# Loading weights by whole 1 MB units instead of 512 KB halves in a two-block fp32 transformer kernel on one core

## The chip, the core and the metric

The kernel runs on one core of a Trainium2 chip. The engines of the core that matter here are TensorE (PE in the profile, with its weight loads as PEld), VectorE (DVE), ScalarE (ACT) and SyncE (SP), whose queue issues nearly all the DMAs. A core has 16 DMA engines, and each DMA is spread over them. The metric is the device time of one execution in microseconds: before the change 2325.99 us, the median of 3 runs (2325.86 to 2328.1).

## The reference

Two transformer blocks, each of two layers, for 256 tokens of width 2048, all in float32. The first block has a multiscale pooling layer and a dilated attention over three groups of 16 heads; the second has a gated spatial mixer and an attention with latent keys and queries, and its norms are modulated by `silu(c) @ ada_w`. Cut to the products with weights, which are what this document is about:

```python
# first block
hdn = rmsnorm(x, norm_a[i]);  proj = hdn @ w_in_a[i]                 # 2048 x 4096
y = einsum('bsgc,gcd->bsgd', multiscale_causal_pool(u), w_grp_a[i])
x = x + (y * scale_a[i] * silu(gate)) @ w_out_a[i]
k_shared, v_shared = rope(kv_in @ w_k), kv_in @ w_v                  # 2048 x 2048 each
proj = rmsnorm(x, norm_b[i]) @ w_in_b[i]                             # 2048 x 8192: 3 groups of queries, a gate
x = x + (merged * silu(gate)) @ w_out_b[i]
# second block
def ada_mod(c, w, b):
    return (jax.nn.silu(c) @ w + b)[:, None, :]                      # 2048 x 6144, 4096 and 6144
h = rms_norm(x, norm_g[i]) * (1.0 + scale) + shift
u, v, z = jnp.split(h @ w_in, 3, axis=-1)                            # 2048 x 12288
x = x + gate * ((u * mixed * jax.nn.silu(z)) @ w_out)                # 4096 x 2048
c_kv, k_r = jnp.split(h_kv @ w_dkv, [KV_LORA_RANK], axis=-1)         # 2048 x 576
kv = rms_norm(c_kv, g_kva) @ w_ukv
c_q, z = jnp.split(h @ w_in, [Q_LORA_RANK], axis=-1)                 # 2048 x 2560
q = rms_norm(c_q, g_qa) @ w_uq
x = x + gate * ((o * jax.nn.silu(z)) @ w_out)
```

## The kernel before, in words

**Units.** The host lays all weights of the big products into 352 units, in the order in which they are used. A unit is a [128, 2048] tile of float32, 1 MB: four chunks of 128 rows of a weight by 512 of its columns. A half is the first or the second two chunks, 1024 columns, 512 KB (`HALF`). In a few products (`dkv`, `uq`) a half has only 576 or 768 columns that are used; it is padded to 1024, and the padding is loaded too.

**Precision.** Each product is made of three passes, and each weight is used as a rounded part and a rest: ACT rounds a half of `raw` into `w_hi` (line 803), DVE subtracts and rounds into `w_lo` (line 1266), and PE multiplies (line 406) x_hi by w_hi, x_hi by w_lo and x_lo by w_hi. A unit is 4 chunks by 2 token tiles by 3 passes, 24 matmuls of 512 columns; a half is 12.

**Buffers and order.** `raw`, `w_hi` and `w_lo` each have two buffers, and unit n uses number n % 2. The loop of a half h of unit n is this:

- SP loads raw(n, h) when `lo_done` tells that w_lo(n-2, h) has been made (lines 311 to 313).
- ACT makes w_hi(n, h) when the half has landed (`raw_in`) and PE is done with half h of unit n-2 (`half_used`); lines 799 to 803.
- DVE makes w_lo(n, h) when w_hi(n, h) is there (`hi_done`).
- PE uses half h, in order (`lo_done`), and counts `half_used`.

**The ada stream.** Beside the units, 258 units of 512 KB of the modulation's weights (`ada_raw`, two buffers) are loaded and worked off by DVE: `add_ada` (lines 1281 and 1283) multiplies two [128, 512] pieces by a column of silu(c) and adds them up. SP's queue has one order for both streams: the two halves of unit n+2, then one ada unit (`load_ada`, line 320), which waits for DVE's steps on the ada unit that had the buffer. DVE's program has `add_ada(m)` right ahead of the two `w_lo` of each unit. This holds from the start of the kernel to about 1670 us; behind that the units are alone.

**Stages.** In this order, by the names in the code: in_a (32 units), grp (4), out_a (16), kv (32), in_b (64, of which the first 16 have no attention beside them), out_b (16), in_v (32), in_uz (64), out_g (32), dkv (8), in_q (8), ukv (8), uq (2), z_uq (18), out_q (16). The order of work on each engine is written out by hand, with loops for what repeats; the kernel has no planner.

In this document a *pair* is two units that follow each other: the loop of a buffer comes round once a pair.

Of the kernel before, what the change touches and what calls it, by code (L numbers as in the profile page):

```python
# [56 lines left out]
HALF = CPU // 2 * NB  # L57
# [11 lines left out]
def half_of(a, n, i):  # L69

    return a[n % 2][:, i * HALF:i * HALF + CPU // 2 * width(n)]
# [123 lines left out]
def build(nc, x, units, ada_units, vectors, tables, masks, pools, rope_2, spatial, g_kr, g_qr, out):  # L195
    with ExitStack() as ctx:
        def sb(name, shape, dt=F32):
            return ctx.enter_context(nc.sbuf_tensor(name, shape, dt))

        def sem(name):  # L200
            return ctx.enter_context(nc.semaphore(name))
# [7 lines left out]
        raw = [sb(f"raw{i}", [P, CPU * NB]) for i in range(2)]  # L209
# [57 lines left out]
        x_in = [sem(f"x_in{t}") for t in range(NT)]  # L267
        tab_in, vec_in, mask_in, pool_in = (sem(n) for n in ("tab_in", "vec_in", "mask_in", "pool_in"))
        ws_in, g_in, stored = sem("ws_in"), sem("g_in"), sem("stored")
        raw_in = [[sem(f"raw_in{i}{h}") for h in range(2)] for i in range(2)]  # L270

        hi_done, lo_done, half_used = sem("hi_done"), sem("lo_done"), sem("half_used")
        bank_free = [sem(f"bank_free{i}") for i in range(2)]
# [25 lines left out]
        @block.sync  # L299
        def _(sp):  # L300
            sp.dma_start(tab[:], tables).then_inc(tab_in, 16)
            for t in range(NT):
                sp.dma_start(res[:, t, :], x[t * P:(t + 1) * P, :]).then_inc(x_in[t], 16)
            sp.dma_start(vec[:], vectors).then_inc(vec_in, 16)

            def load_unit(n0, step=0, j=0):

                src = units[n0] if isinstance(j, int) else units[bass.ds(n0 + step * j, 1)].rearrange("u p n -> (u p) n")
                for i in range(2):
                    if n0 >= 2:  # L310
                        sp.wait_ge(lo_done, 2 * (n0 - 2) + i + 1 + 2 * step * j)
                    cols = slice(i * HALF, (i + 1) * HALF)
                    sp.dma_start(raw[n0 % 2][:, cols], src[:, cols]).then_inc(raw_in[n0 % 2][i], 16)  # L313

            def load_ada(m0, step=0, j=0):

                if m0 >= 2:
                    sp.wait_ge(ada_steps, 2 * m0 - 2 + 2 * step * j)
                src = ada_units[m0] if isinstance(j, int) else ada_units[bass.ds(m0 + step * j, 1)].rearrange("u p n -> (u p) n")
                sp.dma_start(ada_raw[m0 % 2][:], src).then_inc(ada_in[m0 % 2], 16)  # L320

            for n in range(2):
                load_unit(n)
            sp.dma_start(pool_tab, pools).then_inc(pool_in, 16)
            for m in range(2):
                load_ada(m)
            with Loop(sp, UNIT0["grp"] // 2) as j:
                for i in range(2):
                    load_unit(2 + i, 2, j)
                    load_ada(2 + i, 2, j)  # L330
            n0, m0 = UNIT0["grp"] + 2, UNIT0["grp"] + 2
            for n in range(4):
                load_unit(n0 + n)

            sp.dma_start(mask[:], masks).then_inc(mask_in, 16)
            n0, pairs = n0 + 4, (ADA_UNITS - m0) // 2
            with Loop(sp, pairs) as j:
                for i in range(2):
                    load_unit(n0 + i, 2, j)
                    load_ada(m0 + i, 2, j)  # L340
            n0 += 2 * pairs

            sp.dma_start(mask[:, 0:640], rope_2).then_inc(mask_in, 16)
            with Loop(sp, (UNITS - n0) // 2) as j:
                for i in range(2):
                    load_unit(n0 + i, 2, j)
            assert (UNITS - n0) % 2 == 0

            for j in range(4):
                sp.wait_ge(res_ready, 8 + j + 1)  # L350
                sp.dma_start(out.rearrange("(t p) n -> p t n", p=P)[:, :, j * NB:(j + 1) * NB],
                             res[:, :, j * NB:(j + 1) * NB]).then_inc(stored, 16)
            sp.wait_ge(stored, 4 * 16)
# [438 lines left out]
        def _(act):  # L792
            steps = Chain(act, act_steps)

            def split_hi(n0, us=0, j=0):

                if n0 >= UNITS:
                    return
                for i in range(2):
                    act.wait_ge(raw_in[n0 % 2][i], 16 * (n0 // 2 + 1) + 8 * us * j)  # L800
                    if n0 >= 2:
                        act.wait_ge(half_used, 2 * (n0 - 2) + i + 1 + 2 * us * j)
                    act.activation(half_of(w_hi, n0, i), half_of(raw, n0, i), ACT.Copy).then_inc(hi_done, 1)  # L803

            def after(name, b, bs=0, us=0, j=0, units_of=4, skip=0):

                n0 = UNIT0[name] + b * units_of
                for q in range(skip, units_of):
                    split_hi(n0 + 2 + q, us, j)
                act.wait_ge(half_used, 2 * (n0 + units_of) + 2 * us * j)  # L810
                b0 = BLOCK0[name] + b
                return b0 % 2, [banks[2 * (b0 % 2) + t] for t in range(NT)]

            def only_split(name, b, us=0, j=0, units_of=4, skip=0):
                n0 = UNIT0[name] + b * units_of
                for q in range(skip, units_of):
                    split_hi(n0 + 2 + q, us, j)
# [77 lines left out]
            steps.wait()  # L895
            act.activation(stat[:, 2:4], stat[:, 0:2], ACT.Sqrt, scale=1.0 / D, bias=eps).then_inc(rms_ready, 1)
            split_hi(0)

            def split_turned(unit, groups):
# [1123 lines left out]
```

## Time and profile before

| | before |
|---|---|
| runs | 2325.86, 2325.99, 2328.1 us |
| the profiled execution's own time | 2322.2 us |
| its span, first to last instruction | 2320.5 us |
| mean granted TensorE clock | 0.977 |
| PE busy | 2185.0 us (94%), 10034 matmuls |
| DVE busy | 1640.5 us (71%) |
| ACT busy | 1098.5 us (47%) |
| DMA of SP's queue (q1) | 510.71 MB, 64.9% of 16 engines' span |
| issues of raw<-units | 704 of 512 KB, 5.3 us to landing (median) |
| issues of ada_raw<-ada_units | 258 of 512 KB, 6.7 us to landing (median) |

The profiled execution is 3.8 us below the median of the runs; 1.7 us of it lie outside the span. Busy time of PE is that of pipelined matmuls, so 94% says that PE has work nearly all the time, not that it is at its peak. Landing times are from the start of the issuing instruction to the last of the 16 DMA engines' signals.

### The profile page before, as it was taken

How to read it: one execution, taken by the hardware profiler on the slowest of the kernel's cores; microseconds unless marked ns; L12 is line 12 of the kernel's file. 1: busy time of each engine (PE TensorE's matmuls, PEld its weight loads, DVE VectorE, ACT ScalarE, POOL GpSimd, SP SyncE). 2: the span in 40 equal slices, each digit the busy share in tenths (PEclk: the TensorE clock that was granted, in tenths of full speed). 3: DMA queues.
4: the chain of work that ended last, by engine and by line, in shares of the span. 5: the costliest groups of instructions: out<-in, count | busy, mean ns of one | idle time of the engine just before them, and what ended most of it. 6: DMA issues, size and time to landing. Idle time of an engine off the chain costs nothing.

```text
span 2320.5 us, 32554 instructions
## 1 busy us (share of the span) xinstructions
PE 2185.0 (94%) x10034; PEld 1793.9 (77%) x10034; DVE 1640.5 (71%) x2625; ACT 1098.5 (47%) x1639; POOL 5.7 (0%) x14
## 2 busy tenths in 40 slices
PE   6999989999999999978899999999999979999998
PEld 5888768887887878756788788888877868777776
DVE  5666677777889898867677778787755575555554
ACT  5444445434444444424544445454433465867732
POOL 0000000000000000000000000000000000000000
PEclk9999989999999999979999999999999989999999
DMA  7877686878866766647588777777744537534333
GB/s 276 271 273 241 231 278 208 276 267 273 273 241 217 244 231 230 215 163 256 169 277 280 267 281 255 270 265 259 273 153 153 189 120 241 172 113 135 118 127 127
DMA packets 141688, 516.97 MB, mean 223 GB/s; under 512 B 15760, under 2 KB 15888, under 8 KB 140848
## 3 DMA queue, kind: packets, MB, share of 16 engines
q1 hardware_dynamic: 140624, 510.71, 64.9%
q10 hardware_dynamic: 544, 4.19, 0.5%
q0 software_dynamic: 448, 1.11, 0.1%
q8 instruction: 44, 0.72, 0.1%
q14 instruction: 28, 0.23, 0.0%
HBM read 511.76 MB, written 4.19 MB: 222 GB/s over the span
## 4 chain that ended last, share of the span: by engine, by line
PE 66%; DVE 13%; DMA 11%; issue 5%; ACT 4%; SPq 1%; DVEq 1%; ACTq 0%
PE bank L406 58%; DMA ada_raw<-ada_units 9%; DVE w_lo L1266 5%; DVE ada_acc L1283 2%; PE bank L424 2%; DMA raw<-units 1%; PE bank L547 1%; PE bank L450 1%; ACT w_hi L803 1%; PE bank L747 1%; PE bank L745 1%; PE bank L443 1%; SPq L313 1%; PE bank L649 1%; DVE rbuf L1389 1%
## 5 line engine op out<-in xcount | busy, mean ns | idle before, releaser
L803 ACT ACTIVATE w_hi<-raw 128x1024 fp32r<-128x1024 f32 (+1 forms) x704 | 733.9, 1050 | 968.1 <-PE bank L406 699.6
L1266 DVE TENSOR_TENSOR w_lo<-raw,w_hi 128x1024 fp32r<-128x1024 f32 (+1 forms) x704 | 827.3, 1207 | 173.1 <-ACT w_hi L803 172.6
L406 PE MATMUL bank<-w_hi,xa_hi 128*128 128x512 f32 x1952 | 780.3, 400 | 9.6 <-DVE w_lo L1266 6.2
L406 PE MATMUL bank<-w_hi,xa_lo 128*128 128x512 f32 x1952 | 763.5, 391 | 0.0
L406 PE MATMUL bank<-w_lo,xa_hi 128*128 128x512 f32 x1952 | 763.1, 391 | 0.0
L1283 DVE SCALAR_TENSOR_TENSOR ada_acc<-ada_raw,silu_c,ada_acc 128x512 f32<-128x512 f32 x451 | 338.4, 750 | 199.9 <-DMA ada_raw<-ada_units 187.8
L406 PEld LDWEIGHTS bank<-w_hi,xa_hi 128*128 128x128 f32 x1952 | 368.7, 189 | 94.2 <-issue 9.7
L406 PEld LDWEIGHTS bank<-w_hi,xa_lo 128*128 128x128 f32 x1952 | 368.2, 189 | 78.8
L406 PEld LDWEIGHTS bank<-w_lo,xa_hi 128*128 128x128 f32 x1952 | 369.0, 189 | 76.7 <-issue 2.6
L406 PE MATMUL bank<-w_hi,xb_hi 128*128 128x512 f32 (+2 forms) x864 | 341.7, 395 | 12.8 <-DVE rbuf L1410 3.7
L406 PE MATMUL bank<-w_lo,xb_hi 128*128 128x512 f32 (+2 forms) x864 | 332.8, 385 | 0.0
L406 PE MATMUL bank<-w_hi,xb_lo 128*128 128x512 f32 (+2 forms) x864 | 332.4, 385 | 0.0
L406 PEld LDWEIGHTS bank<-w_hi,xb_hi 128*128 128x128 f32 x864 | 166.5, 193 | 47.6 <-DVE w_lo L1266 6.0
L406 PEld LDWEIGHTS bank<-w_hi,xb_lo 128*128 128x128 f32 x864 | 166.0, 192 | 30.5
L406 PEld LDWEIGHTS bank<-w_lo,xb_hi 128*128 128x128 f32 x864 | 166.3, 192 | 30.0 <-issue 1.7
L424 PE MATMUL bank<-tab,side 128*128 128x128 f32 x160 | 29.6, 334 | 50.7 <-DVE side L1362 37.5
L883 ACT ACTIVATE small<-bank 128x384 f32<-128x384 f32 x32 | 15.6, 488 | 110.6 <-PE bank L456 110.6
L424 PEld LDWEIGHTS bank<-tab,side 128*128 128x128 f32 x160 | 22.8, 171 | 57.7 <-DVE side L1362 27.1
L1281 DVE TENSOR_SCALAR ada_acc<-ada_raw,silu_c 128x512 f32<-128x512 f32 x33 | 16.0, 484 | 58.8 <-DMA ada_raw<-ada_units 58.8
L547 PE MATMUL bank<-wide,side 128*128 (+2 forms) x192 | 38.9, 347 | 4.2 <-DVE small L1521 3.9
L1333 DVE TENSOR_TENSOR xb_lo<-bank,xb_hi 128x256 f32 (+1 forms) x64 | 23.3, 416 | 26.7 <-ACT xb_hi L829 26.5
L450 PE MATMUL bank<-side,tab 128*128 128x512 f32 x64 | 34.0, 638 | 8.0 <-DVE mod L1309 4.5
(191 smaller groups left out, 1336.2 us busy)
## 6 DMA issues: line engine op xcount, KB each, us to landing
raw<-units SPq DMA_DIRECT2D x704, 512.0 KB, 5.3
ada_raw<-ada_units SPq DMA_DIRECT2D x258, 512.0 KB, 6.7
res<-x SPq DMA_DIRECT2D x2, 1024.0 KB, 6.9
held<-res ACTq DMA_DIRECT2D x1, 2048.0 KB, 10.7
res<-held ACTq DMA_DIRECT2D x1, 2048.0 KB, 7.7
out<-res SPq DMA_DIRECT2D x4, 512.0 KB, 5.6
side<-spatial POOLq DMA_DIRECT2D x8, 128.0 KB, 5.8
wide<-pools SPq DMA_DIRECT2D x1, 768.0 KB, 13.0
```

The source lines that it names most:

```text
L313: sp.dma_start(raw[n0 % 2][:, cols], src[:, cols]).then_inc(raw_in[n0 % 2][i], 16)
L406: last = pe.matmul(ps[t][:, 0:cols], l, r, start=c == 0 and k == 0, stop=c == CPU * units_of - 1 and k == 2)
L424: last = pe.transpose(bank[0:n, at:at + P], src, ident)
L443: last = pe.matmul(bank[:, c:c + 1], ada_sum[:, (2 * i + c) * P:(2 * i + c + 1) * P], ones[:, 0:1], start=True, stop=True)
L450: pe.matmul(bank[:], ones, diag[d], start=True, stop=True).then_inc(small_done, 1)
L547: last = pe.matmul(bank[:, i * n:(i + 1) * n], q_t[:, 4 * g + h, t * P:(t + 1) * P], at_(keys_flat, (4 * j + h) * S, n), start=True, stop= ...
L649: last = pe.matmul(bank[:, i * S:(i + 1) * S], ws[:, i * P:(i + 1) * P], vmix[:, t, bass.ds(NB * j + i * S, S)], start=True, stop=True)
L745: pe.matmul(bank[:, at:at + n], qn_t[:, h, t * P:(t + 1) * P], at_(keys_flat, (4 * j + h) * S, n), start=True, stop=False)
L803: act.activation(half_of(w_hi, n0, i), half_of(raw, n0, i), ACT.Copy).then_inc(hi_done, 1)
L1266: dve.tensor_tensor(half_of(w_lo, n0, i), half_of(raw, n0, i), half_of(w_hi, n0, i), ALU.subtract)\
L1283: ins = dve.scalar_tensor_tensor(out=(ada_sum if c == KC - 1 else ada_acc)[:], in0=w, scalar=silu_c[:, c:c + 1], in1=ada_acc[:], op0=ALU.m ...
L1333: ins = dve.tensor_tensor(lo, src, hi, ALU.subtract)
```

## The change

A unit is loaded by one DMA of 1 MB instead of two of 512 KB, and there is one semaphore for each `raw` buffer instead of one for each half. SP now waits until w_lo of both halves of unit n-2 has been made, and ACT waits for the whole unit ahead of its first half. ACT's two roundings, DVE's two subtractions, PE's use and the release of the `w_hi` and `w_lo` halves stay as they were.

```diff
-        raw_in = [[sem(f"raw_in{i}{h}") for h in range(2)] for i in range(2)]
+        raw_in = [sem(f"raw_in{i}") for i in range(2)]
@@ load_unit, on SP
-                for i in range(2):
-                    if n0 >= 2:
-                        sp.wait_ge(lo_done, 2 * (n0 - 2) + i + 1 + 2 * step * j)
-                    cols = slice(i * HALF, (i + 1) * HALF)
-                    sp.dma_start(raw[n0 % 2][:, cols], src[:, cols]).then_inc(raw_in[n0 % 2][i], 16)
+                if n0 >= 2:
+                    sp.wait_ge(lo_done, 2 * (n0 - 2) + 2 + 2 * step * j)
+                sp.dma_start(raw[n0 % 2][:], src).then_inc(raw_in[n0 % 2], 16)
@@ split_hi, on ACT
-                for i in range(2):
-                    act.wait_ge(raw_in[n0 % 2][i], 16 * (n0 // 2 + 1) + 8 * us * j)
+                act.wait_ge(raw_in[n0 % 2], 16 * (n0 // 2 + 1) + 8 * us * j)
+                for i in range(2):
                     if n0 >= 2:
                         act.wait_ge(half_used, 2 * (n0 - 2) + i + 1 + 2 * us * j)
                     act.activation(half_of(w_hi, n0, i), half_of(raw, n0, i), ACT.Copy).then_inc(hi_done, 1)
```

SP's queue in the loop that loads both streams (from the unit behind grp's first on to the end of the ada stream), one unit of it. `ISA` rows are the waits; `raw<-units` is the unit, `ada_raw<-ada_units` the ada unit. Before:

```order
L313 ISA [waits lo_done]
L313 DMA raw<-units 128x1024
L311 REGISTER_ALU
L313 ISA [waits lo_done]
L313 DMA raw<-units 128x1024
L318 REGISTER_ALU
L320 ISA [waits ada_steps]
L320 DMA ada_raw<-ada_units 128x1024
```

After (line numbers are two smaller):

```order
L311 ISA [waits lo_done]
L311 DMA raw<-units 128x2048
L316 REGISTER_ALU
L318 ISA [waits ada_steps]
L318 DMA ada_raw<-ada_units 128x1024
```

Three rows are gone, and the first issue of raw stands behind what was the second wait; the ada unit's place, behind the unit's last issue, has not moved.

ACT's program in in_a, two units of it; `raw_in` is the landing, `half_used` PE's release, `w_hi<-raw` the rounding of a half. Before:

```order
L802 REGISTER_ALU [waits raw_in00]
L803 ACTIVATE w_hi<-raw 128x1024 [waits half_used]
L802 REGISTER_ALU [waits raw_in01]
L803 ACTIVATE w_hi<-raw 128x1024 [waits half_used]
L802 REGISTER_ALU [waits raw_in10]
L803 ACTIVATE w_hi<-raw 128x1024 [waits half_used]
L802 REGISTER_ALU [waits raw_in11]
L803 ACTIVATE w_hi<-raw 128x1024 [waits half_used]
```

After:

```order
L800 REGISTER_ALU [waits raw_in0]
L801 ACTIVATE w_hi<-raw 128x1024 [waits half_used]
L800 REGISTER_ALU
L801 ACTIVATE w_hi<-raw 128x1024 [waits half_used]
L800 REGISTER_ALU [waits raw_in1]
L801 ACTIVATE w_hi<-raw 128x1024 [waits half_used]
L800 REGISTER_ALU
L801 ACTIVATE w_hi<-raw 128x1024 [waits half_used]
```

The instructions stand where they stood; only the wait for the second half's landing is gone, and the first half's wait now stands for the whole unit. PE and DVE have the same instructions in the same order, with the same waits.

## Rows read from the trace of the kernel before

**Rows 1.** The page, part 1: busy us (share of the span) and instructions.

```profile
PE 2185.0 (94%) x10034; PEld 1793.9 (77%) x10034; DVE 1640.5 (71%) x2625; ACT 1098.5 (47%) x1639; POOL 5.7 (0%) x14
```

**Rows 2.** Waits, whole program: who waited for whom, us, times, longest us.

```profile
ACT w_hi L803 <- PE bank L406: 699.6, 420, 6.2
ACT w_hi L803 <- DMA raw<-units: 267.8, 156, 4.5
...
PEld bank L406 <- DVE w_lo L1266: 12.9, 19, 2.3
...
PE bank L406 <- DVE w_lo L1266: 9.7, 11, 2.6
```

**Rows 3.** Chain of waits in kv (start us, us, what).

```profile
406.43 6.54 DMA ada_raw<-ada_units
...
417.05 0.33 SPq L313
...
417.64 6.55 DMA ada_raw<-ada_units
```

**Rows 4.** Busy us by stretch: kv, and in_v.

```profile
345.00:540.00 195.00, 189.18 (x857) 154.92 (x856) 148.12 (x228) 84.02 (x107) 0.00 (x0) 0.98 0.76 255
1127.00:1292.00 165.00, 164.85 (x742) 136.21 (x741) 119.93 (x141) 70.06 (x74) 0.00 (x0) 1.00 0.82 278
```

**Rows 5.** Timelines of PE (kv) and PEld (in_v): start us, us, [idle before <-releaser].

```profile
433.55 0.50 PE L406 MATMUL bank<-w_hi,xb_hi 128*128 128x512 f32 x1 [0.69 <-DVE w_lo L1266]
...
1231.20 0.19 PEld L406 LDWEIGHTS bank<-w_hi,xa_hi 128*128 128x128 f32 x1 [0.21 <-DVE w_lo L1266]
```

**Rows 6.** Chain of waits, whole program: ada landings in in_v.

```profile
1132.38 4.83 DMA ada_raw<-ada_units
...
1289.47 6.27 DMA ada_raw<-ada_units
```

**Rows 7.** Timeline of SP in kv.

```profile
415.92 1.47 SPq L313 DMA_DIRECT2D raw<-units  x2
```

**Rows 8.** Timeline of ACT in kv: the halves that rows 7 issue.

```profile
421.62 1.06 ACT L803 ACTIVATE w_hi<-raw 128x1024 fp32r<-128x1024 f32 x1 [3.66 <-DMA raw<-units]
423.04 1.06 ACT L803 ACTIVATE w_hi<-raw 128x1024 fp32r<-128x1024 f32 x1 [0.35 <-DMA raw<-units]
```

**Rows 9.** Line 313: issue to landing, all 704.

```profile
DMA to landing us min/median/max: 3.5/5.3/11.7
```

**Rows 10.** Stretches: a saturated one, then in_v; last columns clock, DMA share, GB/s.

```profile
16.00:18.00 2.00, 0.00 (x0) 0.00 (x0) 2.00 (x4) 2.00 (x3) 0.00 (x0) 1.00 1.00 413
...
1147.50:1148.00 0.50, 0.50 (x4) 0.40 (x3) 0.14 (x2) 0.00 (x0) 0.00 (x0) 1.00 0.39 115
1148.00:1148.50 0.50, 0.50 (x4) 0.42 (x3) 0.50 (x1) 0.49 (x1) 0.00 (x0) 1.00 0.78 311
1148.50:1149.00 0.50, 0.50 (x4) 0.42 (x3) 0.47 (x2) 0.50 (x1) 0.00 (x0) 1.00 1.11 254
1149.00:1149.50 0.50, 0.50 (x4) 0.42 (x3) 0.50 (x2) 0.07 (x1) 0.00 (x0) 1.00 0.54 188
```

**Rows 11.** Timelines of ACT and DVE in in_b's first 16 units.

```profile
612.93 1.06 ACT L803 ACTIVATE w_hi<-raw 128x1024 fp32r<-128x1024 f32 x1 [1.58 <-PE bank L406]
615.65 1.06 ACT L803 ACTIVATE w_hi<-raw 128x1024 fp32r<-128x1024 f32 x1 [1.66 <-PE bank L406]
...
616.44 2.35 DVE L1266 TENSOR_TENSOR w_lo<-raw,w_hi 128x1024 fp32r<-128x1024 f32 x2
```

**Rows 12.** Chain of waits through dkv.

```profile
1915.75 6.12 DMA raw<-units
...
1923.57 4.89 DMA raw<-units
...
1928.48 1.07 ACT w_hi L803
...
1930.95 1.15 PE bank L406 x4
```

## The prediction

> **What bounds the kernel now.** I read the page's first part and then the waits of the whole program. PE is busy for 94% of the span [rows 1], and its waits for `w_lo` come to 12.9 + 9.7 = 22.6 us of 2320.5 [rows 2]. The largest wait is ACT's for PE, 699.6 us: rounding stands ready and PE has not released the buffer. So PE sets the pace nearly everywhere, and a load that comes sooner can give back 22.6 us at most.
>
> The question is where a later load would cost at once. The chain of waits answers it. In kv it does not run through PE but round a ring: an ada unit is issued at 406.43 and lands 6.54 us later; DVE works it off and makes the two `w_lo` of a unit behind it; that lets SP issue the second half of the next raw unit at 417.05 and the next ada unit at 417.64 [rows 3]. One turn is 417.64 - 406.43 = 11.21 us for a pair of units. In in_v it is the same ring: from the ada issue at 1132.38 to that at 1289.47 I count 14 turns, 157.09 / 14 = 11.22 us each [rows 6]. Busy time by stretch then says that PE is as fast as this ring and no faster: busy for 189.18 of 195 us in kv, entry included, and for 164.85 of 165 us in in_v [rows 4]. Last, the timelines show that nothing is left between them: at 433.55 in kv, and at 1231.20 in in_v, PE starts a unit within 0.2 us of the `w_lo` it needs, having waited for it [rows 5]. In these two stages, 32 units or 16 pairs each, whatever lengthens the ring lengthens the kernel.
>
> **The change, step by step.**
>
> 1. *352 issues fewer on SP.* Nothing: SP waits most of the time. What counts is the time from the last `w_lo` to the ada issue, and there one raw issue still stands (0.33 us, then the ada issue at 417.64 [rows 3]), as before. I take the 1 MB issue at the same 0.33 us; if it took 0.1 us more, the ring would grow by 0.1.
>
> 2. *The first half leaves later.* Before, SP issued the halves at 415.92 and, since the pair of issues lasts 1.47 us and one takes 0.33, at 417.06 [rows 3, 7]. The first half had a head start of 1.13 us. Now all of the unit leaves at the second time. The ada unit's issue does not move, but more bytes stand unfinished ahead of it.
>
> 3. *What the head start was worth.* This is the unknown, and I bound it from both sides. Upper end: all of it is lost, +1.13 us a pair. Lower end: the second half now lands at 423.04, 5.98 us after its issue [rows 7, 8], the quickest half anywhere takes 3.5 [rows 9], and a half is 0.524 MB, 1.27 us at the 413 GB/s that the DMA engines reach when they have much queued [rows 10]. A clean stream would land it in 3.5 + 1.27 = 4.8 us, so up to 1.2 us could be won: -1.2 us a pair. The nearest rows are those of 0.5 us each in in_v, behind a first half that came into a queue that had run nearly empty: by 1149.0, when the second half's data could begin, it had moved (115 + 311 + 254) GB/s x 0.5 us = 0.34 MB, or 0.82 us at 413 GB/s; then, with the second half and the ada unit both queued, the rate was still only 188 GB/s [rows 10]. So 0.8 us of real work is lost, while the thin stretch behind it (about 1 us at half rate) should close when a 1 MB transfer begins at once: 0.5 us won. I take +0.3 us a pair.
>
> 4. *The first rounding waits for the whole unit.* The halves land at 421.62 and 423.04 [rows 8]; with one landing at 423.04 the roundings end at 424.1 and 425.2. DVE makes `w_lo` only behind the ada unit. That lands at 417.64 + 6.55 = 424.19 [rows 3], and DVE's work on it is what is left of the time from one landing to the next raw issue (406.43 + 6.54 = 412.97 to 417.05, 4.1 us) without the two `w_lo` (2.35 us [rows 11]), the waits included some 1.7 us. So the first `w_lo` can't start before 425.8 and the second before 427.0, and both roundings are 1.7 us early. Hidden behind the ada unit; were that cover gone, 1.06 us a unit would show.
>
> 5. *Sum over the two tight stages.* 16 pairs x 0.3 = 4.8 us in kv and 4.8 in in_v. The chain stays on the ada ring for the first two pairs of in_uz: 0.6.
>
> 6. *Stages with room.* In in_b's first 16 units, PE releases a buffer at 612.9, takes 2.72 us a half, and so comes to the unit three halves later, at 621.0; its first `w_lo` is done at 616.44 + 1.17 = 617.6 [rows 11]. 3.4 us of room swallows 8 pairs x 0.3 = 2.4 us; out_a has as many pairs. in_a and in_uz have turns, pool products and spreads on PE that the ring does not share. I take 0 for all.
>
> 7. *Behind the ada stream*, from 1670 us on, raw has the DMA engines alone. A load of 1 MB takes the median half's 5.3 us [rows 9] and 1.27 more, 6.6, the two roundings 2.1 [rows 8] and the last `w_lo` 1.2 [rows 11]: 9.9 us for the loop of a buffer, where PE takes 2 x 5.44 = 10.9 us a pair. Hidden, but for dkv, whose units use 576 of 1024 columns, so that PE is quick and loads are bare. There the chain goes from a raw issue at 1915.75 through its 6.12 us and a second one at 1923.57 of 4.89 us to PE at 1930.95 [rows 12]. Now the last load is issued once both its halves' `w_lo` are made, some 1.9 us later (1925.5), and brings 1.27 us more data: it lands at 1925.5 + 4.89 + 1.27 = 1931.7, and rounding and `w_lo` (2.5 us, as from 1928.48 to 1930.95) put PE at 1934.2. +3 us.
>
> 8. *Entry.* The first unit's first rounding waits for 1 MB, but DVE is on its norm rows then: +0.5 us.
>
> Sum: 4.8 + 4.8 + 0.6 + 3 + 0.5 = 13.7 us on the profiled 2322.2, 2335.9 us. The median of the runs is 3.8 us above that execution, so 2339.7, and I say 2340 us.
>
> **The rivals.**
>
> *Whole head start lost.* +1.13 us a pair: 32 tight pairs give 36.2, the 16 pairs of out_a and in_b's start 18.1 less some 2 us of room each, 14; with 3.5 from steps 7 and 8 it is 54 us, 2380. For it speaks that after each block the engines run nearly dry, so time lost at its start is not made up; against it the thin stretch.
>
> *Hidden anyway.* The landing of the ada unit does not depend on when the unit's first bytes left, since backlog of the block before covers it: only steps 7 and 8 stay, +3.5 us, 2329.5. For it: landings of 6.5 us, twice the quickest, look like backlog. Against: the rate falls to 115 GB/s between blocks [rows 10].
>
> *Faster.* Two DMAs a unit instead of three mean fewer starts, each with its own thin stretch on 16 engines. If the ada landing drops by over 0.2 us (the ring then beats PE), PE's waits for `w_lo` shrink in kv and in_v and at their ends; of the 22.6 us [rows 2] about 10 belong to these loads, less 3.5 for steps 7 and 8: -6 us, 2320. It decides as soon as the ada unit lands under 6.3 us in kv.
> The Trainium skill speaks for this one ("DMA: Bandwidth & Descriptors", Rules for kernel authors): for most bandwidth it asks for transfers of 1 MiB or more, and the page puts a fixed 2.0 us on every DMA beside bytes / 436e9. An estimate from that page is 3.2 us for a half or an ada unit and 4.4 for a whole unit; taken one behind another, three DMAs make 9.6 us and two 7.6, so 2.0 us are saved and, less the head start, 0.9 us a unit won, which would give this case in full.
> This case's trace does not agree where the queue is fed: the second half lands 1.42 us behind the first [rows 8], so a start there costs far less than 2 us.
>
> **How the numbers follow.** My forecast (+0.3 a pair, bounds +0.1 to +0.7, 2333 to 2356): 0.45. Whole head start lost: 0.17. Hidden: 0.23. Faster: 0.15. The range that should hold 8 in 10 is 2322 to 2368: it leaves out most of the faster case below and the far part of the first rival above. A measurement of this kernel can tell a change of about 0.2%, 4.7 us, from none. Faster by more than that takes the faster case nearly whole, 0.14; within it are most of the hidden case and edges of its neighbours, 0.24; slower, the rest, 0.62.
>
> **What would show it.** In the profile after: one raw issue a unit, in kv some 0.6 us ahead of the ada issue (step 1); the ada landing from its issue in kv at 6.8 to 6.9 us where it was 6.5, and the ring at 11.5 where it was 11.2 (step 3); DVE never waiting for ACT's `w_hi` in kv and in_v (step 4); PE's waits for `w_lo` higher in kv and in_v and unchanged in in_a, out_a and in_b (steps 5, 6); PE at its first in_q unit 3 us later after the start of dkv (step 7). I am wrong if the ada landing moves by under 0.1 us or over 0.7 us, or if ACT's first rounding turns out late ahead of `w_lo`.

## The result, and the profile after

The changed kernel takes 2315.84 us, the median of 7 runs (2311.66 to 2318.64), where the kernel before, run beside it, takes 2325.86 us, also the median of 7 (six from 2319.32 to 2328.1, and one far outside, 3506.52 us, which the ratio leaves out). The ratio is 0.996, its 95% interval 0.9946 to 0.9975: 10 us faster. The two profiled executions differ by less, 5.8 us of span (2320.5 and 2314.7), and what follows reads those. I had said 2340 us, slower, in a range from 2322 to 2368.

The page of the profile after: busy time, the queue of SP, the chain, and the two issues of weights (the last columns are KB each and the median us to landing).

```profile
span 2314.7 us, 31038 instructions
...
PE 2183.7 (94%) x10034; PEld 1794.8 (78%) x10034; DVE 1645.9 (71%) x2625; ACT 1092.8 (47%) x1639; POOL 5.7 (0%) x14
...
q1 hardware_dynamic: 89936, 510.69, 59.8%
...
PE 83%; DVE 7%; ACT 4%; issue 3%; DMA 2%; DVEq 0%; SPq 0%; ACTq 0%
...
raw<-units SPq DMA_DIRECT2D x352, 1024.0 KB, 4.8
ada_raw<-ada_units SPq DMA_DIRECT2D x258, 512.0 KB, 5.5
```

The engines do what they did [rows 1]. The landings are what changed. The unit of 1 MB is there 4.8 us after its issue, where a half of it took 5.3 [rows 9], and the ada unit is there after 5.5 instead of 6.7 (in kv, where I had expected 6.8 to 6.9 us, after 5.5 instead of 6.6). The ring of kv and in_v [rows 3, 6] is therefore gone from the chain of waits; behind the first units of a stage, PE alone stands there. The chain of after, in kv and in in_v:

```profile
447.30 38.10 PE bank L404 x168
492.67 38.12 PE bank L404 x168
...
1152.20 43.69 PE bank L404 x192
1196.67 43.69 PE bank L404 x192
1241.15 43.69 PE bank L404 x192
```

These rows tell also why so little came of it. From 1152.20 to 1241.15 PE uses 16 units, 8 pairs, in 88.95 us, 11.12 us a pair, with nothing to wait for. The ring before took 11.22 [rows 6]. However short the landing gets, 0.1 us a pair is all that in_v gives back. In kv PE has a little more to do: 8 units from 447.30 to 492.67, 11.34 us a pair. Before, a turn in kv took 11.54 on the average of eight, from the ada issue at 406.43 [rows 3] to this one in the chain of before (two of the eight were made longer by a raw load and by other work of DVE):

```profile
498.76 6.86 DMA ada_raw<-ada_units
```

So kv gives back 0.2 us a pair.

The gain shows as waits of PE for `w_lo`, 17.4 us in all where they were 22.6 [rows 2]. By stretch (0 to 100 us; 345 to 560, kv; 1127 to 1330, in_v and the start of in_uz; 1900 to the end) those of before sum to 3.2, 5.7, 5.1 and 4.5 us. Of after they are these (us, times, longest), first, second and last stretch; the third has no row, as PE did not wait there:

```profile
PEld bank L404 <- DVE w_lo L1264: 4.4, 4, 2.5
PE bank L404 <- DVE w_lo L1264: 2.8, 2, 2.1
...
PEld bank L404 <- DVE w_lo L1264: 0.6, 1, 0.6
PE bank L404 <- DVE w_lo L1264: 0.2, 1, 0.2
...
PE bank L404 <- DVE w_lo L1264: 3.4, 3, 1.7
PEld bank L404 <- DVE w_lo L1264: 3.3, 4, 2.0
```

In kv 5.7 us of waiting became 0.8, and at the end of in_v and the start of in_uz 5.1 became none. At the entry 3.2 became 7.2, and in dkv and behind 4.5 became 6.7. Single executions scatter by as much: k3 below has the same waits and the same median time, and its trace has 5.8 us in kv and 2.1 at the entry; k6, whose program is that of after up to out_a, has 2.4 at the entry. So the rise at the entry can't be laid to the change.

The stages, each from PE's last release of a half in the stage ahead to its own last release, took in us: in_a 211.9 before and 214.6 after, kv 205.0 and 201.4, in_b's first 16 units 93.2 and 92.3, in_v 205.0 and 204.9, in_uz 385.1 and 382.1, dkv 48.9 and 50.3, uq 15.4 and 13.7. The other stages differ by 0.5 us or less each. Together this is the 5.8 us between the two spans. Two of them are not the loads' alone. In uq the mean granted clock was 0.89 before and 1.00 after, and 15.4 us x 0.89 is 13.7, so its 1.7 us are the clock's. In in_v it was 0.97 before and 0.95 after, which hides what the loads gave there.

Why is the landing shorter? The same stretch of in_v as [rows 10], after (last columns: granted clock, DMA share, GB/s):

```profile
1146.50:1147.00 0.50, 0.50 (x4) 0.42 (x3) 0.00 (x0) 0.50 (x2) 0.00 (x0) 1.00 0.35 131
1147.00:1147.50 0.50, 0.50 (x4) 0.42 (x3) 0.24 (x1) 0.50 (x2) 0.00 (x0) 1.00 0.94 377
1147.50:1148.00 0.50, 0.50 (x4) 0.42 (x3) 0.50 (x1) 0.48 (x1) 0.00 (x0) 1.00 1.08 459
1148.00:1148.50 0.50, 0.50 (x4) 0.42 (x3) 0.47 (x2) 0.00 (x0) 0.00 (x0) 1.00 1.01 426
1148.50:1149.00 0.50, 0.50 (x4) 0.39 (x3) 0.50 (x2) 0.00 (x0) 0.00 (x0) 1.00 0.91 360
1149.00:1149.50 0.50, 0.50 (x4) 0.42 (x3) 0.50 (x1) 0.00 (x0) 0.00 (x0) 1.00 0.92 369
```

Before, the rate went 115, 311, 254, 188 GB/s. Now it goes 131, 377, 459, 426 and stays up: the thin stretch has gone. I had put half a microsecond on that. But, beside the waits, three things changed at once with the merged DMA: their number (one for two), the length of a row (8 KB for 4 KB), and the way in which HBM is read. A unit lies in HBM as 128 rows of 8 KB, so a half of before read 4 KB and skipped 4 KB, all the way through the unit, while the merged load reads all 1 MB of it. The experiments separate these.

### The profile page after: what moved, and what is told of

Read it like the earlier page. It is cut to its first block, busy times and chain, and to the rows that moved or that the text cites. A ratio compares the mean times of both kernels' runs of the same rounds, so it can differ in the third digit from the quotient of the medians.

```text
span 2314.7 us, 31038 instructions
## 1 busy us (share of the span) xinstructions
PE 2183.7 (94%) x10034; PEld 1794.8 (78%) x10034; DVE 1645.9 (71%) x2625; ACT 1092.8 (47%) x1639; POOL 5.7 (0%) x14
## 3 DMA queue, kind: packets, MB, share of 16 engines
q1 hardware_dynamic: 89936, 510.69, 59.8%
## 4 chain that ended last, share of the span: by engine, by line
PE 83%; DVE 7%; ACT 4%; issue 3%; DMA 2%; DVEq 0%; SPq 0%; ACTq 0%
PE bank L404 74%; PE bank L422 2%; DVE w_lo L1264 2%; PE bank L545 1%; PE bank L448 1%; DVE ada_acc L1281 1%; DMA ada_raw<-ada_units 1%; PE bank L441 1%; PE bank L745 1%; DMA raw<-units 1%; PE bank L743 1%; ACT w_hi L801 1%; ACT side L854 1%; PE bank L647 1%; PE bank L454 0%
## 5 line engine op out<-in xcount | busy, mean ns | idle before, releaser
L422 PE MATMUL bank<-tab,rbuf 128*128 128x128 f32 (+1 forms) x248 | 34.4, 279 | 5.3 <-DVE rbuf L1788 1.9
```

The costliest lines, as they stand in the source:

```text
L422: last = pe.transpose(bank[0:n, at:at + P], src, ident)
```

## The experiments

The kernel before was run again beside each group of four: its median was 2322.54 us beside k1 to k4, 2326.94 beside the next four and 2323.38 beside the last four, and the ratios are to these.

| kernel | median us | ratio, 95% interval | raw lands | ada lands |
|---|---|---|---|---|
| before | 2325.86 | 1 | 5.3 | 6.7 |
| after | 2315.84 | 0.996, 0.9946 to 0.9975 | 4.8 | 5.5 |
| k1_sp_wait | 2342.58 | 1.0096, 1.008 to 1.0111 | 4.8 | 6.3 |
| k2_act_wait | 2327.51 | 1.0021, 1.0011 to 1.003 | 5.2 | 6.6 |
| k3_one_dma_4k | 2315.68 | 0.9967, 0.9956 to 0.9978 | 5.0 | 5.7 |
| k4_two_dmas_8k | 2525.97 | 1.0891, 1.0871 to 1.091 | 6.3 | 7.4 |
| k5_halves_contiguous | 2309.33 | 0.9926, 0.9904 to 0.9948 | 4.3 | 5.7 |
| k6_ada_first | 2311.49 | 0.9937, 0.9915 to 0.9958 | 4.9 | 5.0 |
| k9_ada_in_two | 2318.66 | 0.9965, 0.9953 to 0.9977 | 4.9 | 5.2 |
| k10_uneven | 2319.07 | 0.9972, 0.9955 to 0.9988 | 4.6 | 5.6 |
| k8_no_ada_loads | 2308.72 | 0.9939, 0.992 to 0.9957 | 4.8 | none |
| k11_sp_wait_contiguous | 2311.21 | 0.9948, 0.993 to 0.9967 | 4.0 | 5.5 |
| k12_one_dma_every_other | 2435.59 | 1.0473, 1.045 to 1.0495 | 6.7 | 7.6 |
| k13_contiguous_ada_first | 2311.04 | 0.9947, 0.9928 to 0.9965 | 4.5 | 4.6 |

"Lands" is the median from issue to landing in us, of the profiled execution; of k9 it is that of each ada DMA of 256 KB, of k10 that of the DMA of 960 KB.

### k1_sp_wait: the later issue alone, with two DMAs

The kernel before, with SP waiting for both `w_lo` ahead of the first half.

```diff
-                        sp.wait_ge(lo_done, 2 * (n0 - 2) + i + 1 + 2 * step * j)
+                        sp.wait_ge(lo_done, 2 * (n0 - 2) + 2 + 2 * step * j)
```

> Still two DMAs of 512 KB a unit and two semaphores, but both are issued behind the second w_lo, so the head start of 1.13 us is gone and nothing else is. If the gain comes from the merged transfer (its size or its rows), this kernel has only the loss: the ada landing stays at 6.7 us or grows to 7 and more, and the time is 2326 to 2340. If the gain came from the halves no longer being issued at three spread times, the ada landing falls to about 5.5 us as in the changed kernel, and the time is about 2316.

Measured: 2342.58 us, ratio 1.0096, some 20 us slower and above the range of both theories. The chain of waits of k1 in in_v:

```profile
1135.34 6.17 DMA ada_raw<-ada_units
...
1156.10 0.33 SPq L313
...
1156.62 0.33 SPq L313
...
1157.21 6.78 DMA ada_raw<-ada_units
...
1296.95 6.45 DMA ada_raw<-ada_units
```

From 1135.34 to 1296.95 there are 14 turns of the ring, 11.54 us each, 0.32 more than the 11.22 of before. But between the last `w_lo` and the ada issue SP now issues both halves, at 1156.10 and 1156.62, which puts 0.52 us into the ring, and the ada landing itself, by its line in the stretch from 1127 to 1292 us, has a median of 6.5 us where before has 6.8. Lost head start and second issue together cost 0.32 us a turn, less than the second issue alone puts in and far less than 1.13. How the 0.32 divides between the two is not shown by this run. k5 below tells it for halves in one piece: it has the head start, the kernel after has not, both issue the ada unit at the same place of the ring, and in in_v the ada landing has a median of 5.5 us in both. The second issue is what a merged load does not pay.

### k2_act_wait: the wait of ACT alone

Both halves are loaded as before; ACT waits for both ahead of its first rounding.

```diff
                 for i in range(2):
                     act.wait_ge(raw_in[n0 % 2][i], 16 * (n0 // 2 + 1) + 8 * us * j)
+                for i in range(2):
```

> Loads as in the kernel before, in halves and at their old times; only ACT waits for both halves ahead of its first rounding. Theory of the prediction's step 4 (hidden behind the ada unit): within 2 us of the kernel before, 2326. Rival: the late first rounding shows, up to 1 us a pair in kv and in_v, 2335 or more.

Measured: 1.0021, 5 us slower, between the 2 us of step 4 and the 9 and more of the rival. Its waits, in kv (345 to 560 us) and from 1900 us on:

```profile
PEld bank L406 <- DVE w_lo L1267: 3.9, 5, 1.2
PE bank L406 <- DVE w_lo L1267: 1.7, 3, 0.8
...
PEld bank L406 <- DVE w_lo L1267: 4.7, 3, 2.0
PE bank L406 <- DVE w_lo L1267: 4.7, 4, 1.7
```

In kv they sum to 5.6 us, before to 5.7: there the rounding was hidden. From 1900 us on they are 9.4 us against 4.5. From 1127 to 1330 us, in_v and the start of in_uz, they are 8.7 against 5.1, although DVE waits for no `w_hi` there, as it did not before; so this rise did not come by the late rounding, and what made it stays open.

### k3_one_dma_4k: one DMA with 4 KB rows

The kernel after, with each unit stored as two halves of 512 KB behind each other (only the host's layout and the way it is read change; the line that forms `src` is left out of this cut and of those below).

```diff
-"units": np.concatenate(parts),
+"units": np.concatenate(parts).reshape(UNITS, P, 2, HALF).transpose(0, 2, 1, 3),
@@ load_unit
-                sp.dma_start(raw[n0 % 2][:], src).then_inc(raw_in[n0 % 2], 16)
+                sp.dma_start(raw[n0 % 2][:].rearrange("p (h n) -> p h n", h=2), src).then_inc(raw_in[n0 % 2], 16)
```

> One DMA of 1 MB a unit with the waits of the changed kernel, but the unit lies in HBM as two contiguous halves, so that each row moved is 4 KB instead of 8 KB. If the number of DMAs makes the gain, the unit lands in 4.8 us, ada in 5.5, and the time is that of the changed kernel, 2316. If the length of the rows makes it, ada lands in 6.5 us or more and the time is 2325 or above.

Measured: 2315.68 us, as after (2315.84). The queue moved 134992 packets instead of 89936 at no loss. It is not the length of a row. Of this run's two theories the number of DMAs was left; a third, the reading pattern, fits it as well, since k3 too reads without skipping.

### k4_two_dmas_8k: two DMAs with 8 KB rows

The kernel after, with the unit loaded by two DMAs of 64 partitions each.

```diff
+                for i in range(2):
+                    rows = slice(64 * i, 64 * (i + 1))
+                    sp.dma_start(raw[n0 % 2][rows, :], src[rows, :]).then_inc(raw_in[n0 % 2], 16)
```

> Two DMAs of 512 KB a unit, each 64 partitions of whole rows of 8 KB, both issued behind the second w_lo, ACT waits for both. If the length of the rows makes the gain, ada lands in about 5.5 to 5.8 us and the time is 2316 to 2318. If the number of DMAs makes it, ada lands in 6.5 us or more and the time is 2325 or above.

Measured: 9% slower, a half lands after 6.3 us. None of the theories had this. The split over partitions brings an effect of its own that is larger than what was to be told apart, so this run says nothing on the number of DMAs; k10 and k11 ask that in its place. Why it is so slow stays open.

The Trainium skill ("DMA: Bandwidth & Descriptors", Rules for kernel authors) says of two transfers to disjoint partition halves not to bother, as both are spread over the same 16 engines, and to use one transfer of 128 partitions. The run agrees with the advice, 2525.97 against 2315.84 us. That there are two transfers behind one another does not explain it: k11 below issues two of 512 KB at the same place, over 128 partitions each, and takes 2311.21 us.

### k5_halves_contiguous: the kernel before, each half in one piece of HBM

Two DMAs with 4 KB rows, the head start and the wait by halves: all is as before, except that a half lies in one piece of 512 KB.

```diff
-"units": np.concatenate(parts),
+"units": np.concatenate(parts).reshape(UNITS, P, 2, HALF).transpose(0, 2, 1, 3),
@@ load_unit
-                    sp.dma_start(raw[n0 % 2][:, cols], src[:, cols]).then_inc(raw_in[n0 % 2][i], 16)
+                    sp.dma_start(raw[n0 % 2][:, cols], src[i]).then_inc(raw_in[n0 % 2][i], 16)
```

> The kernel before, but each half lies in one contiguous block of HBM, where it was every other 4 KB. If reading every other 4 KB was what made the halves slow, the ada landing falls from 6.7 us to about 6 or less and the time to about 2316 without any merging. If it is the number of DMAs, nothing changes: 2320 to 2325.

Measured: 2309.33 us (2307.8 to 2311.04), ratio 0.9926, the lowest ratio of all, and faster than the 2316 us expected. The page and the waits of k5:

```profile
raw<-units SPq DMA_DIRECT2D x704, 512.0 KB, 4.3
ada_raw<-ada_units SPq DMA_DIRECT2D x258, 512.0 KB, 5.7
...
ACT w_hi L803 <- PE bank L406: 925.0, 552, 5.9
...
ACT w_hi L803 <- DMA raw<-units: 31.2, 24, 3.9
...
PE bank L406 <- DVE w_lo L1266: 5.2, 5, 2.6
PEld bank L406 <- DVE w_lo L1266: 4.2, 5, 2.0
```

With the DMAs, their number, sizes and places in SP's queue untouched, a half lands 1.0 us sooner and the ada unit 1.0 us. ACT waits 31.2 us for landings where it waited 267.8 [rows 2], and 306.3 after the change. The change gets the reading right and gives up the halves; this kernel has both. PE's waits for `w_lo` are 9.4 us in all, against 22.6 before and 17.4 after.

### k6_ada_first: the order of the two streams

The kernel after, with the ada unit issued ahead of the raw unit in the longer of the two loops that load both streams, from the third unit of out_a to the end of the ada stream.

```diff
                 for i in range(2):
-                    load_unit(n0 + i, 2, j)
                     load_ada(m0 + i, 2, j)
+                    load_unit(n0 + i, 2, j)
```

> The changed kernel with SP's order turned round in the loop that loads both streams: the ada unit first, then the raw unit. DVE frees the ada buffer 2.4 us before it ends the second w_lo, so the ada unit leaves some 2.4 us sooner and no longer waits for w_lo. If what is left of the ring still costs, PE's waits for w_lo (13.2 us in the changed kernel's two rows of that wait at most) shrink and the time falls by 2 to 6 us against the changed kernel. If PE already sets the pace everywhere, no change within 2 us.

Measured: 2311.49 us, ratio 0.9937. The ada unit lands after 5.0 us and the waits of PEld for `w_lo` are 6.3 us where after has 10.3; against after's 0.996 the intervals overlap, so a gain over after is not shown.

### k9_ada_in_two and k10_uneven: more DMAs, the same bytes

k9 is the kernel after with the ada unit in two DMAs of 256 KB; k10 is the kernel after with the raw unit in two, of 960 and 64 KB.

```diff
@@ k9, load_ada
+                for i in range(2):
+                    cols = slice(i * NB, (i + 1) * NB)
+                    sp.dma_start(ada_raw[m0 % 2][:, cols], src[:, cols]).then_inc(ada_in[m0 % 2], 16)
@@ k10, load_unit
+                for cols in (slice(0, 1920), slice(1920, 2048)):
+                    sp.dma_start(raw[n0 % 2][:, cols], src[:, cols]).then_inc(raw_in[n0 % 2], 16)
```

> The changed kernel, but each ada unit goes in two DMAs of 256 KB instead of one of 512 KB, issued one behind the other: the number of DMAs a unit and ada unit is three again, as before the change, and the raw unit stays whole. Theory of the number of DMAs: the ada landing (the second of the two) 0.5 us and more later than the changed kernel's 5.5 us from the first issue, the ring longer by 0.6 to 1.2 us a pair, time 2320 to 2340. Rival (only the raw unit's splitting matters): 2316.

> The changed kernel, but each unit goes in two DMAs issued together, 960 KB and 64 KB, instead of one of 1 MB. One more DMA a unit with no bytes more. Theory (what an additional DMA costs is its issue on SP and its start on 16 engines, whatever its size): the raw issues take about 0.5 us more ahead of the ada issue, the ada landing is about 6.2 us as in the kernel with two equal halves issued together, and the time is near that one's, 2335 to 2343. Rival (the cost goes with the bytes that are split off): within 5 us of the changed kernel, 2316 to 2321.

Measured: 0.9965 and 0.9972, both within the interval of after. By the medians one DMA more for each unit costs some 3 us over the whole program (by the far ends of the two intervals up to 10), and ada DMAs still land after 5.2 and 5.6 us. It is not free: the second issue stands in the ring, and the profiled executions have PE's waits for `w_lo` at 26.5 us (k9) and 27.5 (k10), where after has 17.4; the ada landings are back on the chain, at 6% and 13% of the span. k10's profile is of its slowest run, 2328.78 us, of twelve from 2308.88. That the number of DMAs is not what made the change faster is shown by k5, with the number of before, and by k11 below. (The loads of k9 and k10 also skip, of k9 every other 2 KB of an ada unit, of k10 512 B or 7.5 KB of each 8 KB row; no harm like that of every other 4 KB shows there.)

### k8_no_ada_loads: the floor

The kernel after without the loads of the ada stream from the third unit on. DVE still does all its steps, on what the buffers hold, so the modulation is not the reference's.

> The changed kernel without the loads of the ada units from the third on; DVE multiplies what the first two left, so the modulation is not the reference's. It shows what of the changed kernel's time hangs on the ada stream. If PE is the bound nearly everywhere, 2305 to 2312; if the ring still holds it up in many places, 2300 or less.

Measured: 2308.72 us, with 376.45 MB on SP's queue instead of 510.69. With a quarter of the traffic gone the kernel is no faster than k5. PE is the bound nearly everywhere, and little is left for a better load: PE's waits for `w_lo` are 6.5 us here and 9.4 in k5.

### k11 and k12: the reading pattern alone

k11 is k1 with each half in one piece of HBM. k12 is k3 with the rows laid so that they are read at 4 KB and skipped at 4 KB: two units share 2 MB, row by row, and one DMA reads 256 rows of 4 KB at a pitch of 8 KB.

```diff
@@ k11 against k1
-                    sp.dma_start(raw[n0 % 2][:, cols], src[:, cols]).then_inc(raw_in[n0 % 2][i], 16)
+                    sp.dma_start(raw[n0 % 2][:, cols], src[i]).then_inc(raw_in[n0 % 2][i], 16)
@@ k12 against after: the host's layout, and the unit as read in a loop
+"units": np.concatenate(parts).reshape(UNITS // 2, 2, P, 2, HALF).transpose(0, 2, 3, 1, 4),
+                src = units[bass.ds(n0 // 2 + step // 2 * j, 1)][:, :, :, n0 % 2, :].rearrange("u p h n -> (u p) h n")
```

> Two DMAs of 512 KB a unit, both issued behind the second w_lo, each from a contiguous block of HBM. It differs from the kernel with the same waits and every other 4 KB (2342.6 us) in the reading pattern alone, and from the changed kernel in the number of DMAs alone. Theory of the reading pattern: 2316 to 2321, what is over the changed kernel being the 0.5 us of a second issue on SP. Theory of the number of DMAs: 2335 or more.

> The changed kernel (one DMA of 1 MB a unit, same waits), but two units are interleaved in HBM so that a unit is read as 256 rows of 4 KB, every other 4 KB of a 2 MB stretch, as the kernel before read its halves. Theory of the reading pattern: the slow landings come back, ada at 6.5 us and more, and since the head start is missing too the time is 2330 to 2345. Theory of the number of DMAs: nothing changes, 2315 to 2318.

Measured: k11 2311.21 us, ratio 0.9948 where k1 has 1.0096; k12 2435.59 us, ratio 1.0473 where k3 has 0.9967. Both went the way of the reading pattern, and both further than expected: k11 is faster than the 2316 to 2321 us, k12 far slower than the 2330 to 2345. The pages of k12 and then k3:

```profile
q1 hardware_dynamic: 134992, 510.69, 63.2%
...
raw<-units SPq DMA_DIRECT2D x352, 1024.0 KB, 6.7
ada_raw<-ada_units SPq DMA_DIRECT2D x258, 512.0 KB, 7.6
```

```profile
q1 hardware_dynamic: 134992, 510.69, 61.3%
...
raw<-units SPq DMA_DIRECT2D x352, 1024.0 KB, 5.0
ada_raw<-ada_units SPq DMA_DIRECT2D x258, 512.0 KB, 5.7
```

Both have 352 DMAs of the same size and the same 134992 packets. Only where the 4 KB rows lie differs, and the landing goes from 5.0 to 6.7 us, that of the ada unit, whose own rows did not move, from 5.7 to 7.6. In 165 us of in_v (first row k12, then k3; k12's in_v begins 62 us later) the rate falls from 283 to 251 GB/s, and PE is no longer full:

```profile
1189.00:1354.00 165.00, 154.51 (x668) 121.94 (x668) 107.90 (x128) 60.63 (x67) 0.00 (x0) 1.00 0.75 251
```

```profile
1127.00:1292.00 165.00, 164.96 (x744) 136.67 (x743) 122.33 (x145) 70.36 (x76) 0.00 (x0) 1.00 0.79 283
```

One reserve: SP's issue of such a DMA lasts 0.55 us, k3's 0.37, which puts 0.18 us of the difference into the ring; the rest, 1.9 us at the ada landing, goes with the pattern.

### k13_contiguous_ada_first: both together

k5 with the order of k6 in the same loop.

> The kernel before with contiguous halves (2309.3 us) and the ada unit issued ahead of the raw unit in the loop that loads both. If the ada ring still costs there, 2304 to 2307; if PE already sets the pace, the same as contiguous halves within 2 us, 2308 to 2311.

Measured: 2311.04 us, ratio 0.9947. DVE waits 7.9 + 3.5 us for ada units where k5 has 97.4 + 34.3, and no time comes of it, as k8 would have it; PE sets the pace.

## Why the prediction was wrong

The cause was settled by three pairs that differ in the reading pattern alone: before and k5 (ratio 0.9926), k1 and k11 (1.0096 and 0.9948), k12 and k3 (1.0473 and 0.9967). Here, loads that take every other 4 KB land late (5.3 us where 4.3 is possible), and the ada unit behind them lands late too (6.7 for 5.7). The kernel before had such loads without anyone's intent, and the change, by asking for the whole unit, did away with them.

*Step 3 is the one that failed.* It took +0.3 us a pair, 0.8 lost with the head start less 0.5 won from the thin stretch; measured is 5.5 against 6.7 us at the ada landing, -1.2, which was the lower end of its own bound. Both terms were off. The 0.8 us of work is not lost: k5 has the head start and after has not, and in in_v both have 5.5; even in k1, with the pattern kept and a second issue added, the ring grew by 0.32 only. And the thin stretch of 188 GB/s was sized at 0.5 us and laid on the start of each DMA, where the gain was 1.2 us and its cause the pattern: with the number and the places of the issues kept, the ada landing in in_v goes from 6.8 to 5.5 us (before, k5) and from 6.5 to 5.4 (k1, k11). I had read "fed but thin" in [rows 10] and explained it by how DMAs start; the diff said in plain sight that `src[:, cols]` takes half of each row and `src` all of it, and I never asked what that does in HBM. The lower bound from 413 GB/s held; the choice inside it rested on a cause that no row showed.

*Step 1* held: one issue of 0.33 us of 1 MB, the ada issue 0.59 us behind it, as SP's timeline after shows. k1 tells what it is worth: a second issue inside the ring is 0.52 us a turn.

```profile
417.10 0.33 SPq L311 DMA_DIRECT2D raw<-units  x1
417.69 0.33 SPq L318 DMA_DIRECT2D ada_raw<-ada_units  x1
```

*Step 2* is right in what moves; by k5 against after it is worth nothing at the ada landing.

*Step 4* (hidden behind the ada unit) held in kv, where k2 leaves PE's waits as they were. Its sign did not come: DVE was never to wait for `w_hi` in kv and in_v, and after the change it does, 2.6 us in kv and 6.8 in in_v, as the ada unit now comes sooner; PE is full there, and it costs nothing.

*Step 5* fell with step 3. Its premise that PE is as fast as the ring and no faster held closely in in_v, 11.12 against 11.22 us a pair. In kv the prediction had the ring from a single turn, 11.21 us; eight turns take 11.54 each, against 11.34 of PE. These two small differences are why the gain stopped where it did.

*Step 6* took 0; out_a (95.5 to 95.0) nearly kept it, in_b's first units (93.2 to 92.3) and in_uz (385.1 to 382.1, partly at its start) gained. k3 and k5, which read without skipping too, have the same 92.3 and 382.1.

*Step 7* had the place right and the size too large. Of after, the chain through dkv:

```profile
1892.78 0.87 PE bank L422 x4
...
1910.32 6.86 DMA raw<-units
...
1919.54 4.81 DMA raw<-units
1924.38 1.07 ACT w_hi L801
1925.47 1.24 DVE w_lo L1264
...
1926.84 13.17 PE bank L404 x57
```

From the four small matmuls of the last norm to PE's first unit behind dkv it is 1926.84 - 1892.78 = 34.06 us; before, they began at 1898.71, and to 1930.95 [rows 12] it is 32.24. That is +1.8 us for +3. The last load is issued later, as forecast, but 1 MB lands in 4.81 us, no later than the half of 4.89 did: the 1.27 us for its second half never came. That the clean reading takes them back fits k12, which has the waits of k3 and the skipping, and takes 53.5 us in dkv where k3 takes 50.8. The share of the later issue is small: dkv takes 48.9 us before, 49.3 in k1 with the later issue alone, and 51.8 in k2 with ACT's wait for the whole unit alone.

*Step 8* had +0.5; in_a lost 2.7 us. Of after, the chain at the entry shows it: one ada unit, issued at 47.62, takes 9.14 us.

```profile
47.62 9.14 DMA ada_raw<-ada_units
...
66.87 0.79 PE bank L441 x8
```

The same matmuls came at 64.18 before. But k6 has the very same program up to out_a, and its in_a took 209.7 us where after's took 214.6; k3, with the same waits, took 211.4, and before 211.9. So the 2.7 us are not shown to be the change's; what it costs at the entry is lost in such scatter.

*The rivals.* "Faster" was the one that came, at a chance of 0.15, from the point it named (the ada unit lands under 6.3 us in kv: 5.5) but for another reason. It reasoned from fewer starts, so that it came true is luck; k9, k10 and k11 have the starts back and by the medians none loses over some 3 us. The Trainium skill's rule that spoke for it ("DMA: Bandwidth & Descriptors", Rules for kernel authors: 1 MiB or more for most bandwidth) points the right way for this change, and its cause is not what worked here: two DMAs of 512 KB in one piece each gave 2309.33 us and one of 1 MB 2315.84. The page fits its fixed 2.0 us to DMAs issued from GpSimd, while these are issued from SP, so the estimate of 0.9 us a unit was drawn from another path. "Whole head start lost" (+1.13 us a pair) is excluded by k1's ring, +0.32 with a second issue in it. "Hidden anyway" was right that the landing does not hang on when the unit's first bytes left, and missed the pattern like the rest.

*Open:* why reading every other 4 KB is slow was not tried, nor at which skips it sets in (k9's loads of 256 KB skip every other 2 KB, to no visible harm). The time that the packets themselves took is no guide: before and k5 have the same 140624 packets, at 64.9% and 65.6% of 16 engines' span. Open is also k4's size.

The Trainium skill ("DMA: Bandwidth & Descriptors", Latency and other measured facts) tells of lost bandwidth where the rows of a tile lie 512 KiB and more apart in HBM, and advises to pad the pitch or to lay tiles out in one piece. Here the rows lie 8 KB apart, far from its case, and the measured loss is the one above; the second piece of advice is what k5 does, and it agrees.

## What to carry to other kernels

When a change merges, splits or reshapes a load, write down for each version which bytes of HBM one DMA reads and what it skips, beside its size and number; a strip of columns of a stored tile is a skipping read (costly here at 4 KB of every 8, not visibly at 2 KB of every 4), and the host can lay it out in one piece at no cost on the chip. A DMA's landing time also depends on what stands in the queue ahead of it: the ada unit's loads were untouched and moved by 1.2 us. And before asking what a shorter landing is worth, work out the pace of the engine that is fed: here PE took 11.12 of the ring's 11.22 us in in_v and 11.34 of 11.54 in kv, and so a landing 1.2 us shorter was worth 0.1 and 0.2 a pair. Last, before a small change of one stage is explained, look at how that stage scatters between executions of the same code: in_a alone took 209.7 and 214.6 us.

## What the runs showed of the hardware

Loads with 4 KB rows at a pitch of 8 KB landed after 5.3 us where the same rows in one piece took 4.3 (two DMAs a unit, before and k5), after 4.8 where they took 4.0 (both issued together, k1 and k11), and 6.7 where they took 5.0 (one DMA a unit, k12 and k3). In the last case SP's issue also grew from 0.37 to 0.55 us. Row length by itself, 4 KB or 8 KB, made no difference (2315.68 and 2315.84 us). A 1 MB load split over two DMAs of 64 partitions made the kernel 9% slower. Two raw issues that follow each other in SP's loop are 0.52 us apart (k1). And 134 MB of traffic less (k8) made the kernel no faster than the best layout did (2308.72 and 2309.33 us).
